# A hybrid decoder step on eight cores: another order of the first stages on the even cores, another split of M's drains on the odd ones

**Profile.** One profiled execution on the slowest core, in us unless ns is written; L12 is line 12 of the kernel. 1 busy time (PEld: TensorE's weight loads), 2 busy tenths in 40 slices (PEclk: granted clock), 3 DMA queues, 4 the chain that ended last, 5 costly groups with the idle time before them and its releaser, 6 DMA issues.

```text
span 2590.6 us, 37733 instructions; the slowest of 8 cores (2513.7 to 2590.6 us)
## 1 busy us (share of the span) xinstructions
PE 2455.1 (95%) x13921; PEld 1288.1 (50%) x14012; DVE 1052.9 (41%) x2054; ACT 676.6 (26%) x1324; POOL 149.7 (6%) x285
## 2 busy tenths in 40 slices
PE   1698999999999999999999999999999999999997
PEld 1354545454455555555554555545545554554553
DVE  2631535355454233221223544434443443345357
ACT  2333444444111222100012532112201220221134
POOL 0000000000000000000000000000000000000000
PEclk9998999999999999999999999999999999999999
DMA  8142455454566576643253243333235323433344
GB/s 207 33 92 72 90 139 98 131 107 100 134 156 167 146 173 168 190 66 66 49 143 66 43 73 66 70 66 66 42 62 98 66 40 67 81 66 64 66 84 155
DMA packets 85461, 250.38 MB, mean 97 GB/s; under 512 B 8180, under 2 KB 10340, under 8 KB 82694
## 3 DMA queue, kind: packets, MB, share of 16 engines
q0 software_dynamic: 40464, 144.79, 32.0%
q1 hardware_dynamic: 44808, 103.08, 11.9%
HBM read 345.72 MB, written 46.52 MB: 151 GB/s over the span
## 4 chain that ended last, share of the span: by engine, by line
PE 91%; DMA 2%; DVE 2%; issue 2%; ACT 2%; SPq 0%; another core or an unknown queue 0%; DVEq 0%; POOL 0%; ACTq 0%; POOLq 0%
PE ps L916 86%; DMA ring<-wflat 1%; DMA a_S<-sgla 1%; PE ps L1103 1%; PE ps L1096 1%; PE ps L1072 1%; PE ps L1083 1%; ACT L1220 1%; PE ps L929 0%; DMA a_xb<-xo 0%; PE ps L942 0%; PE ps L1080 0%; DVE a_nT L1489 0%; DVE a_alr L1489 0%; ACT a_Ao L1220 0%
## 5 line engine op out<-in xcount | busy, mean ns | idle before, releaser
L916 PE MATMUL ps<-a_nT,ring 128*128 128x406 bf16 (+3 forms) x4224 | 757.5, 338 | 5.1 <-ACT a_ogT L1220 4.3
L916 PE MATMUL ps<-a_n2T,ring 128*128 128x406 bf16 (+1 forms) x4224 | 727.6, 334 | 0.0
L916 PEld LDWEIGHTS ps<-a_nT,ring 128*128 128x128 bf16 x4224 | 408.2, 98 | 335.4 <-issue 28.2
L916 PEld LDWEIGHTS ps<-a_n2T,ring 128*128 128x128 bf16 x4224 | 408.5, 97 | 318.1 <-issue 1.6
L916 PE MATMUL ps<-ring,a_actb 128*128 128x512 bf16 (+1 forms) x1693 | 355.2, 380 | 2.5 <-issue 1.0
L2100 POOL DMA_DIRECT2D ring<-wflat x280 | 148.8, 542 | 2353.2 <-PE ps L916 2334.2
L916 PEld LDWEIGHTS ps<-ring,a_actb 128*128 128x128 bf16 (+1 forms) x1728 | 159.2, 99 | 198.1 <-issue 13.0
L1489 DVE TENSOR_TENSOR a_z<-a_z,ps 128x512 f32<-128x512 f32 x216 | 147.4, 687 | 250.8 <-PE ps L916 249.2
L1492 DVE TENSOR_SCALAR a_gc<-a_gte,sb_cst 128x404 f32<-128x404 f32 (+3 forms) x176 | 66.9, 380 | 367.8 <-ACT a_gte L1220 367.8
L1495 DVE SCALAR_TENSOR_TENSOR a_gc<-a_gte,sb_cst,a_gc 128x404 f32<-128x404 f32 (+3 forms) x352 | 188.5, 535 | 38.1 <-DVE a_gc L1495 1.4
L1220 ACT ACTIVATE a_asb<-ps 128x406 bf16<-128x406 f32 (+1 forms) x132 | 66.8, 506 | 516.6 <-PE ps L916 516.6
(11 more groups left out here) (127 smaller groups left out, 1397.7 us busy)
## 6 DMA issues: line engine op xcount, KB each, us to landing
ring<-wflat POOLq DMA_DIRECT2D x272, 512.0 KB, 7.4
a_S<-sgla SPq DMA_DIRECT2D x64, 512.0 KB, 5.3
o_glas<-a_S SPq DMA_DIRECT2D x64, 512.0 KB, 3.4
a_xb<-xo SPq DMA_DIRECT2D x9, 1024.0 KB, 16.3
a_z<-xo SPq DMA_DIRECT2D x9, 1024.0 KB, 9.7
y<-a_z SPq DMA_DIRECT2D x18, 512.0 KB, 2.7
o_glap<-a_U SPq DMA_DIRECT2D x4, 512.0 KB, 2.8
ring<-wflat POOLq DMA_DIRECT2D x8, 256.0 KB, 8.5
```

Source lines behind the costliest of these rows:

```text
L916: ins = pe.matmul(ps[p0:p0 + M, b, 0:N], lhsT=lhs(kc), rhs=rhs(kc), start=kc < split, stop=kc >= kcn - split)
```

**Timings so far.**

| what | value |
|---|---|
| median of 3 runs | 2591.08 us (2590.34 to 2594.97) |
| profiled execution, its own time | 2592.14 us |
| its span | 2590.6 us |
| spans of the even cores | 2584.5 to 2590.6 us |
| spans of the odd cores | 2513.7 to 2521.0 us |
| TensorE busy, core 4, whole span | 2455.1 us (95%) |
| TensorE busy, core 4, 0 to 50 us | 3.45 us |
| TensorE busy, core 4, 50 to 150 us | 67.9 us |

**Computes.**

```python
n = rmsnorm(x, norm_mix_g)
cb, cc, ch, q, k, v, g, a_lr, gate_a, gate_b = jnp.split(n @ w_in, SPLIT_POINTS, axis=-1)
uc, conv_new = causal_dwconv(cc * ch, conv_prev, conv_mix_w)
y_a = (cb * uc) @ w_conv_out
logg = jax.nn.log_sigmoid(a_lr @ w_gate_up + b_gate) / GATE_TAU    # a_lr: 16 columns
o, S = gla_chunked(q, k, v, logg, gla_prev, chunk)                  # 4 heads, dk 256, dv 512
o = rmsnorm(o, gla_norm_g)
y_b = (o * jax.nn.silu(g)) @ w_gla_out
merged = jax.nn.sigmoid(gate_a) * y_a + jax.nn.sigmoid(gate_b) * y_b
h = x + merged @ w_o
a, gt = jnp.split(rmsnorm(h, norm_ffn_g) @ w_ffn_up, 2, axis=-1)
gc, ffn_new = causal_dwconv(gt, ffn_prev, ffn_conv_w)
out = h + (jax.nn.silu(gc + ffn_conv_b) * a) @ w_ffn_down
```

**Modification.** On the even cores the V weights are issued without a wait, the second G block of head 0 is loaded ahead of K and Q, and the G loads wait for the fifth and the eighth x tile. V runs four tiles behind the transposes instead of one. Both G blocks of head 0 run ahead of K and Q; the second one no longer carries head 0's small steps, which go, one each, behind the G groups of head 1. The first sample steps come later, and a higher rate (0.38 for 0.30) catches them up in the conv stage. On the odd cores ScalarE drains a quarter of the M groups more: those with kh = 1 and dc % 4 == 1, besides all with kh = 0.

```diff
         pl.append(("w_in", 0, 16, O_V, 512))
         pl.append(("w_in", 0, 16, O_G, 256))
+        pl.append(("w_in", 0, 16, O_G + 256, 256))
         pl.append(("w_in", 0, 16, O_K, 256))
         pl.append(("w_in", 0, 16, O_Q, 256))
-        pl.append(("w_in", 0, 16, O_G + 256, 256))
...
+        order = list(range(1, 1 + R.NFULL)) + [R.NCH]
+        small = list(range(1 + R.NFULL, R.NCH)) + [0]
...
             self.do(("own2", i, 0))
-            if i >= 2 and R.TILES[i - 1][1] == 128:
-                v(i - 1)
+            if i >= 5:
+                v(order.pop(0))
             self.do(("own2", i, 1))
...
-        v(R.NCH)
-        for t in range(1 + R.NFULL, R.NCH):
-            v(t)
+        for ti in order:
+            v(ti)
         self.do(("lg", 0, 0, 2))
         self.do(("lg", 0, 1, 2))
-        self.add("g1", 0, 0)
-        v(0)
-        self.add("g1", 0, 1)
-        self.add("g2", 0, 0)
-        self.add("g2", 0, 1)
-        self.add("p3")
-        b = self.next_blk()
-        for c in range(2):
-            for i in range(3):
-                g(c, i, b)
+        for ti in small:
+            v(ti)
+        for item in [("g1", 0, 0), ("g1", 0, 1), ("g2", 0, 0), ("g2", 0, 1), ("p3",)]:
+            self.do(item)
+        for g2 in range(2):
+            b = self.next_blk()
+            for j in range(2):
+                for i in range(3):
+                    self.add("G", 0, 2 * g2 + j, i, banks=(self.dbank(),), blk=b)
...
         gates = self.gates(1)
+        lg = [it for it in gates if it[0] == "lg"]
         b = self.next_blk()
         for i in range(3):
             for dk in range(2):
                 self.add("Q", 0, i, dk, banks=(self.dbank(),), blk=b)
-                self.do(gates.pop(0))
-        todo = self.prep(0)
-        b = self.next_blk()
-        for c in range(2, 4):
-            for i in range(3):
-                g(c, i, b)
-                for _ in range(2):
-                    if gates:
-                        self.do(gates.pop(0))
-                    elif todo:
-                        self.do(todo.pop(0))
-        for it in todo:
-            self.do(it)
-        self.smp_ready = 1
-        self.add("smp_first")
+                self.do(lg.pop(0))
+        for it in gates:
+            if it[0] != "lg":
+                self.do(it)
+        self.pend = self.prep(0)
+
+    def catch_up(self):
+
+        if self.pend:
+            self.do(self.pend.pop(0))
+            if not self.pend:
+                self.smp_ready = 1
+                self.add("smp_first")
...
                         self.add("G", h, 2 * g2 + j, i, banks=(self.dbank(),), blk=b)
+                        self.catch_up()
                         self.smp_tick(SR_G)
...
+        rate_c = SR_C if R.NPRE else SR_C + 0.08
...
-                    tick(SR_C)
+                    tick(rate_c)
...
+def on_act(dc, kh):
+
+    return kh == 0 or dc % 4 == 1
...
-            if kh == 0:
+            if on_act(dc, kh):
                 b = filled(bk[0])
                 for x in range(2):
-                    ins = go(L.Mt[x][:, dc, :], ps[:, b, x * 256:(x + 1) * 256], AF.Copy,
+                    ins = go(L.Mt[2 * kh + x][:, dc, :], ps[:, b, x * 256:(x + 1) * 256], AF.Copy,
...
-            if kh == 1:
+            if not on_act(dc, kh):
...
-        if i < 2:
-            q.wait_ge(S.x[K.xbuf[2 + i]], 16)
+        if i in K.after_x:
+            q.wait_ge(S.x[K.xbuf[K.after_x[i]]], K.x_at[K.after_x[i]])
...
+        self.after_x = {0: 2, 1: 3} if R.NPRE else {1: 4, 2: 7}
```

More of the change, by code:

```diff
@@ L196, in __init__ @@
         self.blk_end = {}
+        self.pend = []
         self.build()
@@ L374, in own_first @@
         bv = self.next_blk()
+        order = list(range(1, 1 + R.NFULL)) + [R.NCH]
+        small = list(range(1 + R.NFULL, R.NCH)) + [0]
         def v(ti):
             self.add("V", 0, ti, banks=(self.dbank(),), blk=bv)
-        def g(c, i, b):
-            self.add("G", 0, c, i, banks=(self.dbank(),), blk=b)
         self.add("own1", 0)
```

**Effect.** The edit saved 0.87% of the run time.

The changed kernel takes 2569.59 us (median of 3 runs) against 2591.08 us: a ratio of 0.9913 with a 95% interval of 0.9884 to 0.9942, so it is 0.9% faster. The forecast was 2542 us (2522 to 2563): the direction was right, the gain of 21.5 us is 44% of the 49 forecast. Some executions of most kernels here, the kernel before among them, are disturbed from outside and several per cent longer; the comparisons, and the times quoted for experiments, leave them out.

The account below looks back on a forecast made before the run. The even cores end the run, with TensorE busy nearly all the time except in the opening and head 0's small steps. Gains of 39 + 10 = 49 us give 2542 us, range 2522 to 2563, the lower end set by the odd cores.

Parts of the forecast that it names:

- the opening: Even cores, start to first G drain: last low-rank third multiplied at about 78 us instead of 117, 39 us earlier.
- the even cores set the end, and the odd cores' M split: Core 4 needs 2590.6 us, core 1 2520.9: odd cores' M savings are hidden, even cores win at most about 70 us.
- head 0's small steps under the next G are worth 10 us net: TensorE, 200 to 225 us: 11.3 us idle and some 3 lost to the clock, less 4 charged, net 10 us.
- the block of gate steps: Head 1's gate steps stand in one block before that G's drains; charged at 4 us.
- tiles 0 to 4 are done, and V can begin, by about 35 us: Opening on even cores: with V's weights issued first and V four tiles behind, tiles 0 to 4 done by about 35 us.
- the way to a slower kernel: V's weights delay x tiles, last third again at 117, gate block stalls G over 14 us: about 2597 us; slower 0.04.
- tiles 5 to 10 take 33 us and the two low-rank stops 10: Opening: tiles 5 to 10 with a V each cost 6 x 5.54 = 33 us, plus 10 us for two low-rank stops.
- the 26.5 us from the last third to the first G drain stay: End of the opening: this 26.5 us stretch stays, but remaining V tiles and three G groups fill it for TensorE.

**Why the prediction was wrong in size.**

The main cause of the measured gain of 21.5 us is twofold: V runs four tiles behind the transposes, and head 0's small steps go under the next G. On core 4 the opening, up to the first drain of G, became 11.7 us shorter (143.63 to 131.98 us), and the stretch from there to head 0's first state step 11.8 us. In runs, the later order with the opening of before took 2586.0 us, 8.3 less than the kernel before beside it (2594.3). With V four tiles behind as well, but V's weights still waiting for x tile 2, 2574 to 2575 us were measured, 11 us less again; the G loads wait for later x tiles there too, and that was not tried apart. Issuing V's weights at once brought nothing clear of the noise: the changed kernel took 2570.3 us beside the later experiments, with executions from 2567.7 to 2578.3.

The gain is half of the forecast because the opening gave 12 us where 39 were expected. By the forecast V could begin at about 35 us; it began at 59.5, and in no order that was run before 53.9. From 12.5 to 60 us the DMA engines were busy for 0.94 of the time or more in every kernel, mostly with x and V, and whichever went first held up the other.

**That the even cores set the end, and the odd cores' M split (ScalarE drains 20 of the 32 M groups there instead of 16) is hidden:** right. The even cores took 2562.0 to 2567.9 us, the odd ones at most 2523.9.

**That head 0's small steps under the next G are worth 10 us net:** right. TensorE's idle time between 200 and 225 us fell from 11.3 to 4.5 us and the granted clock rose from 0.77 to 0.93; the wait for the block of gate steps, put at 4 us, was 4.5. The later order was worth 11.8 us in the trace. About 2.3 us of it only moved to later stages: one sample step instead of four, of 0.78 us each on TensorE, stands ahead of head 0's first state step. That leaves 9.5.

**That tiles 0 to 4 are done, and V can begin, by about 35 us:** this is the step that failed. They were done at 54.1 us. The forecast put the first G drain at 35 + 33 + 10 + 26.5 = 104.5 us and it came at 131.98; this step is 19 of the 27.5 us between them. Two terms were left out of the sum. V's weights, issued first, shared the DMA engines with the x tiles, so tile 4 was in at 40.45 us; the flight of x tile 2 rose from 10.48 to 20.64 us. With V's weights held back to x tile 2, tiles 0 to 4 were done at 43.6 us, and held back to tile 4, at 43.2: this term is some 11 of the 19 us. I had seen it only as the way to a slower kernel and had not put it into the likeliest case. And VectorE splits the gate weights behind tile 2, from 43.2 to 47.2 us, ahead of the drains of tile 2's transposes, which start at 47.18. TensorE waited 7.04 us there, and as long (7.04 and 7.46) in the two runs with V's weights held back: most of the other 8 us.

The Trainium skill's page "DMA: Bandwidth & Descriptors", section "Issuing engines are not separate DMA queues", says that transfers issued by different engines end up on the same 16 DMA engines and interleave. The trace agrees: the DMA engines are busy for 0.99 of the time between 25 and 50 us, and each transfer that went first delayed the other.

**Was it then the early issue of V's weights?** For the late tiles in good part, for the time no. When V's weights again waited for x tile 2, tile 4's statistics ran at 31 us instead of 42, but tile 5's only at 47.7, and VectorE, in its line, drained tile 4 behind tile 5; the first V stood at 56.8 us, and the kernel took 2574 to 2575 us, no less than the changed one. When they waited for tile 4, they were late themselves: the first V stood at 58.0 us, behind a wait of 9.22 us for them. All of x and V are 45 us of all 16 DMA engines (3.2 us for a MB of x, 5.8 for a MB of V as it lands), counted from about 12.5, so an order of loads cannot bring all of it in before about 57 us; it can choose what is done while they come. Holding V's weights back to tile 4 chose better: the kernel took 2561.6 us, and the first G drain came 6 us earlier. By the trace that is because the first low-rank third was finished before the V groups began, which then followed at 6.8 us instead of 7.7. With the two G blocks held back as well the kernel took 2561.9 us, the same, so they were not what held V.

That V cannot begin earlier than about 54 us is not shown. It needs less than all of x: x tiles 0 to 4 and V are 26 us of the DMA engines by the same rates, which makes about 38.5 us (an estimate), and neither an order in which tiles 5 to 8 wait behind V nor one with fewer bytes was tried.

**That tiles 5 to 10 take 33 us and the two low-rank stops 10:** 49.8 us instead of 43, 7 of the 27.5 us. The stops were longer than allowed, since they too hung on the loads: the copies that spread the first third's gate input were up to 6.78 us in flight beside the last loads, and TensorE waited 3.7 us for them in its line. With the gate products placed two tiles later the V groups followed at 6.4 us instead of 7.4 (means of the four even cores, in runs side by side), and the first G drain came 4.4 us earlier; the time, 2566.6 against 2570.3 us, is not clear of the noise.

**That the 26.5 us from the last third to the first G drain stay:** 28.1, 1.6 more. In the trace the sums of the two small V tiles now stand on VectorE ahead of the gate scan.

The sum closes: 19.1 + 6.8 + 1.6 = 27.5 us lacked in the opening, where 39 were forecast and 11.7 came.

**What was gained by V four tiles behind, then?** Not an early start but, by the trace, a shorter stay among the transposes. Before, eight V groups stood in the slow loop of transposes and drains; now six do, and three run back to back in about 3.5 us each, with five and a half tiles transposed before the first V instead of two and a half.

**What to carry to other kernels.**

Before moving a load to the front, add up the DMA engines' time of everything that must land before the step that is to start early, and of whatever is already under way beside it: if the engines are full, the first transfer's gain is the next one's delay, and the order only decides which work fits into the wait. In-line engines pay for this twice, since small copies in the middle of the chain wait behind the bulk; place what depends on them further back than an idle machine would ask for. And a long wait taken out of one place is worth what the next wait in line leaves, so follow the first tile through every engine, with its one-time work, before putting a time on its end.

**What the runs showed of the hardware.**

The weight loads, cast from f32 to bf16 on the way, cost the DMA engines more for each MB that lands: in the run with the G blocks held back 0.327 x 75/4.26 = 5.8 us of all 16 engines for a MB, against 0.460 x 75/10.72 = 3.2 us for a MB of x in f32. The ratio is 1.8, near that of the bytes read, which is 2. A copy of 12.8 KB within SBUF landed in a median of 1.8 us in the changed kernel and in up to 6.8 us while larger loads were under way.
